# Moving the shift of the sample caches from ScalarE's DMA queue in the mixer phase to GpSimd's in the projection phase

## The chip, the cores and the metric

The kernel runs on one core of a Trainium2 chip. A time is the device time of one execution in microseconds (us). The kernel before was run three times, and its median stands for it. One further number, the span, is what the profiler sees from the first to the last instruction of the profiled execution.

## The reference, cut to what matters

One layer of a hybrid decoder: an RMSNorm, one input projection, a gated delta rule (4 heads) beside a dilated sliding-window attention (8 heads), an output projection, a final RMSNorm. It is computed for a prompt of 2048 tokens and for 8 samples of 4 new tokens each. The samples bring caches of 2048 rows of keys and of values; each row has 8 x 64 floats, 2 KB. What the change touches is only this piece of the result:

```
k_ext = jnp.concatenate([k_win.astype(x.dtype), kb], axis=1)
v_ext = jnp.concatenate([v_win.astype(x.dtype), vb], axis=1)
...
keep = k_win.shape[1]
new_k, new_v = k_ext[:, -keep:], v_ext[:, -keep:]
```

For each sample the new cache is the old one without its first 4 rows, and the 4 new rows behind it. So rows 4 to 2047 of 16 caches (8 samples, keys and values) are copied from device memory to device memory, shifted by 4 rows: 2044 rows, 4088 KB each, 65.4 MB in all as the change's side of it counts them (584 KB x 112). Nothing in the kernel reads that copy. The 4 new rows are written elsewhere, in the sample phase.

## The kernel before, in words

The kernel is five phases behind one another, each closed by a barrier of all engines (`in_phase`): `project`, `gates`, `mixers`, `sample`, `output`. Engines run their own programs and meet at semaphores.

**project** (from the start to about 960 us). After the norm and the turning of x, a loop over `j` (4 rounds) goes through 8 kinds of columns (q, k, v, za, wq, wk, wv, zb); a kind of one round is a tile `t = 8 j + y`, 32 in all, and one more short one behind them. A tile is four products, chunks `c` of 512 tokens, each of 24 matmuls into its own bank `pj[c]`; each product raises `pj_done` by one. Around it:

- SyncE (SP) issues every DMA. After the first product of tile t (and 16 small matmuls for the samples) it loads the weights of tile t + 2 (L155) and then stores the results: L167 (turned tiles), L179 (`sil`), L182 (`zr`), L186 and L188 (`hi` and `lo` of wq and wk).
- ScalarE (ACT) begins its tile with the high half of the next tile's weights (`split`, L363), for which it waits for the load, and then empties the banks. `hi`, `lo`, `zr` and the turned tile have two buffers each, so chunk c waits until the store of chunk c - 2 has landed, as here:

```
act.wait_ge(hi_stored[c % 2], 16 * (2 * (2 * j + (kind == "wk")) + c // 2) + 16)
```

- VectorE (DVE) makes the low half of the weights (L464), the short convolution (L472, L475), `lo` (L494) and the copies of turned tiles (L503).
- The tensor engine (PE) waits for a bank (`pj_free[c]`) and for the weights, and two chunks behind a product it runs a small step (`post`) on what ACT and DVE made of it.
- GpSimd (POOL) takes part in the norm only; then it sets `raw_head` and has nothing more to do until the barrier.

**mixers** (about 1010 to 1985 us). The order of its steps is written out by `head_order()` (a list `BODY` for two heads, repeated in a loop over `i`, 4 rounds) and each engine walks through the same list. For each of 16 blocks `qb` of a head there are the steps score (PE), mask and maximum (DVE L1256, L1260), `exp` (ACT L1171), `turn` (PE L1111 transposes, ACT L1177 copies), mix (PE L1119), norm (DVE L1269), flip (PE L1106) and gate; the steps of the delta rule are woven in. ACT also issues the shift of the caches: it is cut into 7 pieces of 292 rows per cache, one piece in front of the first turn of each of the blocks 1 to 14, keys first. At its end ACT waits until all 112 pieces have landed. SP loads the operands of the head after next while a head runs.

Of the kernel before, what the change touches and what calls it, by code (L numbers as in the profile page):

```python
# [16 lines left out]
DEC_BATCH = 8  # L17
DEC_SEQ = 4
NS = DEC_BATCH * DEC_SEQ
PAST = 2048  # L20
# [11 lines left out]
CHUNK = 512  # L32
NCH = SEQ // CHUNK
NT = SEQ // P
PIECES = 7
PIECE = (PAST - DEC_SEQ) // PIECES


KINDS = ("q", "k", "v", "za", "wq", "wk", "wv", "zb")
# [10 lines left out]
def flat(t):  # L50
    return t.rearrange("p a b -> p (a b)")
# [15 lines left out]
def project(nc, env, D):  # L67

    with ExitStack() as ctx:
        sb = lambda n, s, d=F32: ctx.enter_context(nc.sbuf_tensor(n, s, d))  # L70
        ps = lambda n: ctx.enter_context(nc.psum_tensor(n, [P, CHUNK], F32))
        sem = env.sem
# [36 lines left out]
        w_hi_done, w_lo_done, pj_done, sam_mm, sam_row_done, sam_turned, sam_free = (  # L109
            sem(n) for n in ("w_hi_done", "w_lo_done", "pj_done", "sam_mm", "sam_row_done", "sam_turned", "sam_free"))  # L110
# [3 lines left out]
        sil_stored = [sem(f"sil_stored{c}") for c in range(NCH)]  # L114
        tok_stored, hi_stored, lo_stored, z_stored = ([sem(f"{n}{s}") for s in range(2)] for n in ("tok_stored", "hi_stored", "lo_stored", "z_stored"))
        seen = sem("seen")
        tail_done, tail_stored = sem("tail_done"), sem("tail_stored")
        raw_head, ab_evac, ab_turned = sem("raw_head"), sem("ab_evac"), sem("ab_turned")
        block = ctx.enter_context(nc.Block())

# [89 lines left out]
        @block.gpsimd  # L210
        def _(pool):
            pool.memset(ident[:], 0.0).then_inc(ident_set, 1)
            pool.memset(ones[:], 1.0).then_inc(ones_done, 1)
            pool.wait_ge(ident_set, 1)
            pool.affine_select(out=ident[:], in_=ident[:], compare_op=ALU.not_equal, fill=1.0, base=0,
                               pattern=[[-1, P]], channel_multiplier=1).then_inc(ident_done, 1)
            pool.sem_inc(hT_lo_done, TMP_CREDIT)

            def h_low(n, rows, cols):

                for b in range(2):
                    pool.wait_ge(hT_hi_done, 2 * n + b + 1)
                    ks = slice(4 * b, 4 * b + 4)
                    t = tmp[:, b, 0:4 * rows].rearrange("p (k t) -> p k t", k=4)
                    pool.tensor_tensor(hT_lo[:, ks, cols], t, hT_hi[:, ks, cols].bitcast(F32), ALU.subtract).then_inc(hT_lo_done, 1)

            with pool.Fori(0, NT) as n:
                h_low(n, P, bass.ds(P * n, P))
            pool.memset(raw[:, 0:TAIL], 0.0).then_inc(raw_head, 1)

        @block.tensor
        def _(pe):
# [566 lines left out]
def turned_bank(step):  # L799

    k = TURNS.index(step)
    before = TURNS[k - 2]
    number = GROUPS_BEFORE[before[1]] + before[2] if before[0] == "turn" else before[1]
    return k % 2, before[0], number, k < 2
# [50 lines left out]
def mixers(nc, env, D):  # L855

    with ExitStack() as ctx:
        sem = env.sem
# [23 lines left out]
        head_stored = [sem(f"head_stored{e}") for e in range(2)]  # L882
        chunk_stored = [sem(f"chunk_stored{e}") for e in range(2)]
        delta_stored = sem("delta_stored")
        shifted = sem("shifted")
        O_CREDIT, S_CREDIT, PT_CREDIT = 2, 2, 4
        block = ctx.enter_context(nc.Block())

# [3 lines left out]
        @block.sync  # L892
        def _(sp):
            load_head = lambda h, e: load_head_from(sp, D, env, h, e)
            load_chunk = lambda c, e: load_chunk_from(sp, D, env, c, e)

            def store(i, e, load):

                h = 2 * i + e
                for u in range(2):  # L900
                    c = 2 * h + u
                    sp.wait_ge(S["gated_a"], c + 2)
                    sp.sem_inc(S["seen"], 1)
                    sp.dma_start(D.mix[0:QK_W, bass.ds(P * c, P)].rearrange("(h p) t -> p h t", p=P), za[u][:]).then_inc(chunk_stored[u], 16)
                    if load or e == 0:
                        sp.wait_ge(chunk_stored[u], 16 * h + 16)
                        load_chunk(c + 2, u)
                sp.wait_ge(S["o_gated"], NT + NT * (h + 1))
                sp.sem_inc(S["seen"], 1)
                sp.dma_start(D.mix[bass.ds(HD * h + QK_W, HD), :], zb[e][:]).then_inc(head_stored[e], 16)  # L910
                if load:
                    sp.wait_ge(head_stored[e], 16 * i + 16)
                    load_head(h + 2, e)

            with sp.Fori(0, SW_HEADS // 2 - 1) as i:
                for e in range(2):
                    store(i, e, True)
            for e in range(2):
                store(SW_HEADS // 2 - 1, e, False)
            sp.wait_ge(S["state_made"], NT + 1)  # L920
            sp.dma_start(D.new_delta.rearrange("h k v -> k h v"), state[:]).then_inc(delta_stored, 16)
            sp.wait_ge(delta_stored, 16)
            for e in range(2):
                sp.wait_ge(head_stored[e], 16 * SW_HEADS // 2)
                sp.wait_ge(chunk_stored[e], 16 * NT // 2)
# [12 lines left out]
        def col(t, c, h):  # L938
            return t[:, bass.ds(c, 1), h]
# [182 lines left out]
        @block.scalar  # L1122
        def _(act):
            act.sem_inc(S["turned_out"], NG)
            for n in "decay_exp tl_made o1_made oss_made".split():
                act.sem_inc(S[n], 1)

            def delta(c, u, step):
                if step == "decay":
                    act.wait_ge(S["decay_mm"], c + 2)  # L1130
                    act.wait_ge(S["attn_made"], c + 1)
                    act.activation(flat(dec[:]), d_ps[0][:], ACT.Exp).then_inc(S["decay_exp"], 1)
                elif step == "pairs_t":
                    act.wait_ge(S["pairs_mm"], c + 2)
                    act.activation(flat(tl[:]), d_ps[0][:], ACT.Copy).then_inc(S["tl_made"], 1)
                elif step == "state":
                    act.wait_ge(S["ks_mm"], 2 * c + 2)
                    act.wait_ge(S["ors_b"], c + 1)
                    for h in range(H):
                        ins = act.activation(o1[:, h, :], d_ps[0][:, P * h:P * h + P], ACT.Copy, scale=col(E.egc, c, h))  # L1140
                    ins.then_inc(S["o1_made"], 1)
                elif step == "update":
                    act.wait_ge(S["oo_made"], c + 2)
                    for h in range(H):
                        ins = act.activation(o1[:, h, :], oo[:, h, :], ACT.Square, accum_out=oss[:, h:h + 1])
                    ins.then_inc(S["oss_made"], 1)

            def shift(b, old, new, piece):
                rows = slice(PIECE * piece, PIECE * piece + PIECE)
                after = slice(PIECE * piece + DEC_SEQ, PIECE * piece + PIECE + DEC_SEQ)  # L1150
                act.dma_start(new[bass.ds(b, 1), rows, :], old[bass.ds(b, 1), after, :]).then_inc(shifted, 16)

            with act.Fori(0, SW_HEADS // 2) as i:
                for e, step, *a in BODY:
                    hh = 2 * i + e
                    if step == "delta":
                        name, u = a
                        delta(4 * i + 2 * e + u, u, name)
                        continue
                    qb = a[0]  # L1160
                    if step == "turn" and a[1] == 0 and 1 <= qb <= PIECES:
                        shift(hh, D.cache_k, D.out_k, qb - 1)
                    if step == "turn" and a[1] == 0 and PIECES < qb <= 2 * PIECES:
                        shift(hh, D.cache_v, D.out_v, qb - 1 - PIECES)
                    if step == "exp":
                        g = a[1]
                        if g == 0:
                            act.wait_ge(S["max"], NT * hh + qb + 1)
                            act.wait_ge(S["linv"], NT * hh + qb + 1)
                        x = sc[:, qb % 2, CHUNK * g:P * min(GROUP * g + GROUP, qb + 1)]  # L1170
                        act.activation(x, x, ACT.Exp, bias=nmax[:, qb % 2:qb % 2 + 1], accum_out=lsum[:, qb % 4, g:g + 1]).then_inc(S["exped"], 1)  # L1171
                    elif step == "turn":
                        n = GROUPS_BEFORE[qb] + a[1]
                        w = P * min(GROUP, qb + 1 - GROUP * a[1])
                        act.wait_ge(S["turned"], NG * hh + NG + n + 1)
                        act.wait_ge(S["mixed"], NG * hh + n + 1)
                        act.activation(pt[:, n % 4, 0:w], pt_ps[turned_bank((step, qb, *a[1:]))[0]][:, 0:w], ACT.Copy).then_inc(S["turned_out"], 1)  # L1177
            act.wait_ge(shifted, 16 * 2 * PIECES * DEC_BATCH)

        @block.vector  # L1180
        def _(dve):
# [853 lines left out]
```

## Time and profile before

| | |
|---|---|
| device time, median of 3 runs | 2425.31 us (2425.25 to 2426.96) |
| profiled execution, its own time | 2426.96 us |
| its span | 2425.2 us |
| PE busy | 2194.0 us (90%) |
| DVE, ACT, POOL busy | 933.8, 772.2, 305.6 us |
| moved by DMA | 274.14 MB, of it 67.01 MB by ACT's queue |
| mean granted TensorE clock | 0.953 of full |

The profile shows when each engine was busy, what it waited for when it was not, and how long each DMA took from its issue until it landed. A share in "busy" says where an engine is used, and only the waits say what the time hangs on.

### The profile page before, as it was taken

To read this page: it belongs to the slowest core of one execution; us is meant where nothing else is said; L and a number is where in the kernel's file an instruction comes from. 1 tells how busy PE (TensorE), PEld (TensorE's weight loads), DVE (VectorE), ACT (ScalarE), POOL (GpSimd) and SP (SyncE) were. 2 spreads that over 40 slices of the span, in tenths; PEclk is the share of its full clock that TensorE was granted. 3 is DMA by queue.
4 is the path that set the end of the run, shared out by engine and by line. 5 is a ranking of instruction groups with operands and counts; after the bars stand their busy time and mean duration, and the time that the engine had idled before them with its cause. 6 is when DMAs were issued, how large, how long until landed. Compare 5 with 4: busy or idle time off the path is not lost. (4 is left out here: it accounts for less than half of the span.)

```text
span 2425.2 us, 40402 instructions
## 1 busy us (share of the span) xinstructions
PE 2194.0 (90%) x13254; PEld 1807.8 (75%) x13254; DVE 933.8 (39%) x2542; ACT 772.2 (32%) x1793; POOL 305.6 (13%) x316
## 2 busy tenths in 40 slices
PE   4899999999999995299989998999899976999997
PEld 2688888888888882198979897989798974556664
DVE  5541142134114210454545454545454543222221
ACT  5421131122122111244435443544354432122221
POOL 4200000000000000211111111111111114111110
PEclk9999999999999997599999999999999985999999
DMA  4223323322332335933635363535352225455551
GB/s 130 59 78 97 77 71 83 89 73 79 101 76 63 87 87 50 244 106 97 174 105 166 99 172 102 169 104 167 109 162 95 85 67 155 146 159 164 165 152 55
DMA packets 199865, 274.14 MB, mean 113 GB/s; under 512 B 38772, under 2 KB 161140, under 8 KB 190212
## 3 DMA queue, kind: packets, MB, share of 16 engines
q1 hardware_dynamic: 188852, 204.74, 31.6%
q10 hardware_dynamic: 10832, 67.01, 8.3%
q8 instruction: 110, 1.80, 0.3%
q14 instruction: 71, 0.58, 0.1%
HBM read 201.70 MB, written 136.87 MB: 140 GB/s over the span
## 5 line engine op out<-in xcount | busy, mean ns | idle before, releaser
L259 PE MATMUL pj<-hT_hi,w_hi 128*128 128x512 f32 (+1 forms) x1056 | 423.8, 401 | 21.0 <-DVE w_lo L464 21.0
L260 PE MATMUL pj<-hT_lo,w_hi 128*128 128x512 f32 (+1 forms) x1056 | 413.5, 392 | 0.0
L261 PE MATMUL pj<-hT_hi,w_lo 128*128 128x512 f32 (+1 forms) x1056 | 413.3, 391 | 0.0
L1177 ACT ACTIVATE pt<-pt_ps 128x512 f32<-128x512 f32 (+2 forms) x320 | 170.9, 534 | 423.7 <-PE pt_ps L1111 421.0
L1119 PEld LDWEIGHTS o_ps<-vt,pt 128*128 128x128 f32 x2176 | 282.1, 192 | 19.1 <-issue 8.1
L1119 PE MATMUL o_ps<-vt,pt 128*128 128x64 f32 x2176 | 281.5, 269 | 0.0
L1256 DVE CUSTOM_DVE_ANT_0 sc<-s_ps,win 128x512 f32<-128x512 f32 (+2 forms) x320 | 193.0, 610 | 173.8 <-PE s_ps L1095 137.3
L259 PEld LDWEIGHTS pj<-hT_hi,w_hi 128*128 128x128 f32 (+1 forms) x1056 | 195.8, 185 | 66.9 <-DVE w_lo L464 18.8
L261 PEld LDWEIGHTS pj<-hT_hi,w_lo 128*128 128x128 f32 (+1 forms) x1056 | 195.8, 185 | 46.8 <-issue 1.2
L260 PEld LDWEIGHTS pj<-hT_lo,w_hi 128*128 128x128 f32 (+1 forms) x1056 | 196.1, 186 | 41.7 <-issue 0.9
L1171 ACT ACTIVATE sc<-sc,nmax 128x512 f32<-128x512 f32 (+2 forms) x320 | 207.8, 650 | 36.2 <-DVE nmax L1260 36.2
L1094 PE MATMUL s_ps<-kh,qs 128*128 128x512 f32 (+2 forms) x320 | 147.8, 462 | 50.7 <-issue 50.7
L1111 PE MATMUL pt_ps<-ident,sc 128*128 128x128 f32 x1088 | 177.8, 279 | 10.8 <-ACT sc L1171 10.8
L1111 PEld LDWEIGHTS pt_ps<-ident,sc 128*128 128x128 f32 x1088 | 131.8, 152 | 21.0 <-issue 17.1
L1046 PE MATMUL d_ps<-d_tt,cross 128*128 128x64 f32 x768 | 140.5, 275 | 0.0
L1045 PE MATMUL d_ps<-cross,d_tt 128*128 128x64 f32 x640 | 121.5, 271 | 0.0
L1095 PE MATMUL s_ps<-kl,qs 128*128 128x512 f32 (+2 forms) x320 | 119.4, 379 | 0.0
L1742 PE MATMUL y_bank<-wo_hi,mh 128*128 128x512 f32 (+1 forms) x272 | 111.6, 410 | 6.3 <-POOL ml L1727 5.3
L1046 PEld LDWEIGHTS d_ps<-d_tt,cross 128*128 128x128 f32 x768 | 112.7, 192 | 0.0
L588 POOL IOTA dist<- 128x656 int32 x1 | 0.7, 679 | 882.9 <-POOLq L1978 882.9
L475 DVE SCALAR_TENSOR_TENSOR acc<-raw,conv_wt,acc 128x512 f32<-128x512 f32 x144 | 108.3, 752 | 9.1 <-DVE acc L472 0.3
L1743 PE MATMUL y_bank<-wo_lo,mh 128*128 128x512 f32 (+1 forms) x272 | 107.2, 394 | 0.0
(356 smaller groups left out, 3167.1 us busy)
## 6 DMA issues: line engine op xcount, KB each, us to landing
out_dram<-in_cache_k_win_dram ACTq DMA_DIRECT2D x56, 584.0 KB, 7.1
out_dram<-in_cache_v_win_dram ACTq DMA_DIRECT2D x56, 584.0 KB, 4.2
w_raw<-in_w_in_dram SPq DMA_DIRECT2D x35, 512.0 KB, 7.1
qk_ch<-sil SPq DMA_DIRECT2D x32, 256.0 KB, 2.4
z_ch<-xr SPq DMA_DIRECT2D x32, 256.0 KB, 2.4
wqk<-hi SPq DMA_DIRECT2D x32, 256.0 KB, 3.0
wqk<-lo SPq DMA_DIRECT2D x32, 256.0 KB, 3.0
out_dram<-xr SPq DMA_DIRECT2D x32, 256.0 KB, 2.8
```

Of the source, the lines that this page charges most:

```text
L259: pe.matmul(out, w_hi[s][:, k, 0:m], hT_hi[:, k, cols], start=(k == 0), stop=False)
L260: pe.matmul(out, w_hi[s][:, k, 0:m], hT_lo[:, k, cols], start=False, stop=False)
L261: mm = pe.matmul(out, w_lo[s][:, k, 0:m], hT_hi[:, k, cols], start=False, stop=(k == KT - 1))
L1045: pe.matmul(d_ps[0][:, 64 * h:64 * h + 64], tt[:, h, :], blocks(x, l, 0)[:, h], start=True, stop=True)
L1046: mm = pe.matmul(d_ps[0][:, 256 + 64 * h:256 + 64 * h + 64], x[:, h, :], blocks(tt[:], l, 1)[:, h], start=True, stop=True)
L1094: pe.matmul(s_ps[n % 2][:, 0:w], q, kh[e][:, ks], start=True, stop=False)
L1095: pe.matmul(s_ps[n % 2][:, 0:w], q, kl[e][:, ks], start=False, stop=True).then_inc(S["scores"], 1)
L1111: mm = pe.transpose(pt_ps[s][:, P * (b % GROUP):P * (b % GROUP) + P], sc[:, qb % 2, P * b:P * b + P], ident[:])
L1119: mm = pe.matmul(o_ps[qb % 2][:, 0:HD], pt[:, n % 4, P * (b % GROUP):P * (b % GROUP) + P], vt[e][:, b, :], start=(b == 0), stop=(b == qb))
L1171: act.activation(x, x, ACT.Exp, bias=nmax[:, qb % 2:qb % 2 + 1], accum_out=lsum[:, qb % 4, g:g + 1]).then_inc(S["exped"], 1)
L1177: act.activation(pt[:, n % 4, 0:w], pt_ps[turned_bank((step, qb, *a[1:]))[0]][:, 0:w], ACT.Copy).then_inc(S["turned_out"], 1)
L1256: dve.tensor_tensor_reduce(sc[:, s, CHUNK * g:CHUNK * g + w], s_ps[n % 2][:, 0:w], E.win[:, at:at + w], SCALE, -3.0e38, ALU.add, ALU.max, ...
```

## The change

The shift leaves ACT's program in `mixers` and goes into POOL's program in `project`. There a loop over the 8 samples waits for the first product of every fourth tile (`pj_done >= 16 b + 1`) and then issues two DMAs, the keys and the values of sample b, each whole: 16 DMAs of 4088 KB instead of 112 of 584 KB. POOL waits for all of them before the barrier at the end of `project`; ACT's wait at the end of `mixers` goes.

```
-PIECES = 7
-PIECE = (PAST - DEC_SEQ) // PIECES
...
+            with pool.Fori(0, DEC_BATCH) as b:
+                pool.wait_ge(pj_done, 16 * b + 1)
+                pool.sem_inc(seen, 1)
+                for old, new in ((D.cache_k, D.out_k), (D.cache_v, D.out_v)):
+                    pool.dma_start(new[bass.ds(b, 1), 0:PAST - DEC_SEQ, :], old[bass.ds(b, 1), DEC_SEQ:PAST, :]).then_inc(shifted, 16)
+            pool.wait_ge(shifted, 16 * 2 * DEC_BATCH)
...
-            def shift(b, old, new, piece):
-                rows = slice(PIECE * piece, PIECE * piece + PIECE)
-                after = slice(PIECE * piece + DEC_SEQ, PIECE * piece + PIECE + DEC_SEQ)
-                act.dma_start(new[bass.ds(b, 1), rows, :], old[bass.ds(b, 1), after, :]).then_inc(shifted, 16)
...
-                    if step == "turn" and a[1] == 0 and 1 <= qb <= PIECES:
-                        shift(hh, D.cache_k, D.out_k, qb - 1)
-                    if step == "turn" and a[1] == 0 and PIECES < qb <= 2 * PIECES:
-                        shift(hh, D.cache_v, D.out_v, qb - 1 - PIECES)
...
-            act.wait_ge(shifted, 16 * 2 * PIECES * DEC_BATCH)
```

## Rows read from the trace of the kernel before

**Rows 1.** The page: shares and clock in 40 slices.

```profile
PE 2194.0 (90%) x13254; PEld 1807.8 (75%) x13254; DVE 933.8 (39%) x2542; ACT 772.2 (32%) x1793; POOL 305.6 (13%) x316
...
PE   4899999999999995299989998999899976999997
```

**Rows 2.** Windows of the projection and mixer loops: us, engines' busy time, clock, DMA share, GB/s.

```profile
95.00:930.00 835.00, 822.02 (x4073) 673.53 (x4071) 233.68 (x359) 181.78 (x325) 0.00 (x0) 0.99 0.31 82
1080.00:1985.00 905.00, 844.08 (x6683) 791.75 (x6681) 465.96 (x1638) 405.65 (x1104) 157.46 (x179) 0.97 0.43 126
```

**Rows 3.** All waits of PE, 95 to 940 us: total, times, longest.

```profile
PE pj L259 <- DVE w_lo L464: 18.3, 1, 18.3
```

**Rows 4.** SP's timeline: weight loads of tiles 0, 1, 8, 9, 28.

```profile
91.48 0.38 SPq L155 DMA_DIRECT2D w_raw<-in_w_in_dram  x1
117.54 0.41 SPq L155 DMA_DIRECT2D w_raw<-in_w_in_dram  x1
...
299.71 0.40 SPq L155 DMA_DIRECT2D w_raw<-in_w_in_dram  x1
325.76 0.41 SPq L155 DMA_DIRECT2D w_raw<-in_w_in_dram  x1
...
823.94 0.41 SPq L155 DMA_DIRECT2D w_raw<-in_w_in_dram  x1
```

**Rows 5.** DMA page: queues (packets, MB, share), issues by line (KB, median landing).

```profile
q1 hardware_dynamic: 188852, 204.74, 31.6%
q10 hardware_dynamic: 10832, 67.01, 8.3%
...
w_raw<-in_w_in_dram SPq DMA_DIRECT2D x35, 512.0 KB, 7.1
...
wqk<-hi SPq DMA_DIRECT2D x32, 256.0 KB, 3.0
```

**Rows 6.** Line 1151, the shift: its instructions on ACT's queue (min/median/max ns).

```profile
L1151 ACTq MOVE out_dram<-in_cache_k_win_dram x112: 29/29/38, 1018.1 to 1890.8; - x112
...
L1151 ACTq FUSED_REGOPS  x56: 55/55/60, 1018.0 to 1890.6; - x56
L1151 ACTq DMA_DIRECT2D out_dram<-in_cache_k_win_dram x56: 527/528/669, 1018.2 to 1890.8; - x56
```

**Rows 7.** Waits of PE and ACT, 1080 to 1985 us.

```profile
PE pt_ps L1106 <- DVE ob L1269: 22.2, 21, 1.5
PE s_ps L1094 <- issue: 12.2, 3, 4.1
PE pt_ps L1106 <- issue: 11.8, 8, 1.5
PE pt_ps L1111 <- ACT sc L1171: 8.6, 14, 1.0
...
ACT pt L1177 <- issue: 2.3, 9, 0.4
```

**Rows 8.** Timeline where a head begins, ACT and its queue.

```profile
1264.08 0.54 ACTq L1151 DMA_DIRECT2D out_dram<-in_cache_k_win_dram  x1
1264.80 0.49 ACT L1177 ACTIVATE pt<-pt_ps 128x384 f32<-128x384 f32 x1 [0.35 <-issue]
```

**Rows 9.** DMA in 1400 to 1490 us, where 9 shift pieces are issued.

```profile
q10 hardware_dynamic: 320, 5.98, 19.4%
...
out_dram<-in_cache_v_win_dram ACTq DMA_DIRECT2D x7, 584.0 KB, 4.4
```

**Rows 10.** Loads of kh: 955 to 1000 us (no shift), 1505 to 1535 us (six pieces).

```profile
kh<-wqk SPq DMA_DIRECT2D x4, 512.0 KB, 12.3
...
kh<-wqk SPq DMA_DIRECT2D x2, 512.0 KB, 12.2
```

**Rows 11.** The end of a tile's first product, the weight load, the split that reads it.

```profile
531.78 0.39 PE L261 MATMUL pj<-hT_hi,w_lo 128*128 128x512 f32 x1
...
534.20 0.41 SPq L155 DMA_DIRECT2D w_raw<-in_w_in_dram  x1
...
559.13 1.04 ACT L363 ACTIVATE w_hi<-w_raw 128x1024 fp32r<-128x1024 f32 x1
```

**Rows 12.** A late store of hi: issue, PE around it, ACT's wait; PE's end.

```profile
199.68 0.43 SPq L186 DMA_DIRECT2D wqk<-hi  x1
...
209.62 0.39 PE L261 MATMUL pj<-hT_hi,w_lo 128*128 128x512 f32 x1
...
211.21 0.60 ACT L406 ACTIVATE hi<-pj 128x512 fp32r<-128x512 f32 x1 [6.00 <-DMA wqk<-hi]
...
959.22 0.40 PE L261 MATMUL pj<-hT_hi,w_lo 128*8 128x512 f32 x1
```

**Rows 13.** Landing of the first weight load (L155 in 88 to 116 us).

```profile
DMA to landing us min/median/max: 19.4/19.4/19.4
```

**Rows 14.** POOL's wait from the norm to the next phase.

```profile
POOL dist L588 <- POOLq L1978: 882.9, 1, 882.9
```

More of the change, by code:

```diff
@@ L116, in project @@
         seen = sem("seen")
-        tail_done, tail_stored = sem("tail_done"), sem("tail_stored")
+        shifted, tail_done, tail_stored = sem("shifted"), sem("tail_done"), sem("tail_stored")
         raw_head, ab_evac, ab_turned = sem("raw_head"), sem("ab_evac"), sem("ab_turned")
@@ L884, in mixers @@
         delta_stored = sem("delta_stored")
-        shifted = sem("shifted")
         O_CREDIT, S_CREDIT, PT_CREDIT = 2, 2, 4
```

## The prediction

> **What bounds the kernel now.** I read the page's slices first, to see where PE is full and where it is not; then the windows of the two loops that the change touches; then PE's waits in each of them, since they say what a change there could give back; then the DMA views, for what the moved transfers cost and what they could disturb.
>
> PE is busy 90% of the span [rows 1]. In the loop of `project` it is the only thing that counts: 822.02 us busy of 835 between 95 and 930 us, and in that stretch and a little beyond it waited once, 18.3 us, at the tail behind the last short tile [rows 2, 3]. So tiles come at PE's own pace: the load in tile 0 is issued at 91.48 us and that in tile 8 at 299.71 us, 208.2 us for eight, and in both rounds the second tile comes 26.06 and 26.05 us behind the first [rows 4]. In the mixer loop PE is busy 844.08 us of 905 [rows 2]. Its idle time there stands in four rows: 22.2 us for VectorE's scaled output, 12.2 us in three places at a loop's return, 11.8 us at the end of heads, 8.6 us for ScalarE's exp [rows 7]. No DMA is among them, in either loop.
>
> So both the stretch that the shift leaves and the one that it enters are held by PE. The change adds no work to PE and takes none away. What it could move are waits.
>
> **What leaves the mixers.** Each of 112 pieces costs ACT's sequencer 528 ns of DMA issue, 55 ns of register work and two moves of 29 ns [rows 6]: 0.64 us, 72 us in all. What of that lies on PE's path?
>
> - ACT's arithmetic is 405.65 us of 905 [rows 2]; with 72 us of issues it is still about half free, and an issue runs while an exp before it is still being worked off. Where the copy behind an issue did come late, the wait is charged to issue: 2.3 us in 9 places over the whole loop, at most 0.4 us each [rows 7]. One such place is the third block of a head: the issue at 1264.08 us takes 0.54 us and the copy of `pt` starts 0.35 us late [rows 8].
> - PE waits for ACT only 8.6 us in 14 places, and always for an exp (L1171), never for that copy (L1177) [rows 7]. A piece stands in front of a turn, so it can delay the copy directly and the exp only through it.
> - The transfers themselves: the head operands that share the engines with them land no later for it. `kh` takes 12.3 us where no shift is under way and 12.2 us where six pieces are issued [rows 10], and they are needed a whole head later.
>
> The gain lies between 0 and 2.3 us, and I take 0, because what is late (the copy) is not what PE waits for. ACT's wait at the end of the phase is for pieces of which the last is block 14 of the last head; no wait for them shows.
>
> The Trainium skill ("DMA: Bandwidth & Descriptors", "Issuing engines are not separate DMA queues") says that issuing from another engine saves only the sequencer's time, since all transfers run on the same 16 engines. By it the gain is at most those same 72 us of a queue that is not the bound; the row says how little of it surfaces.
>
> **What enters the projection: volume.** 16 DMAs of 4088 KB, two at a time. The old pieces took 8.3% of 16 engines over 2425.2 us [rows 5], 201 us for all, so a pair (an eighth) is 25.2 us of all 16 engines. The upper bound is 14 pieces one behind the other at their landing of 4.4 us [rows 9], 62 us. A piece does run on all engines: nine issued in 90 us, with one begun before, leave 320 packets and 5.98 MB, 10 x 16 of data and 10 x 16 small ones that signal the end [rows 9]. The whole cache rows are just as contiguous, so I expect the same spread. The pairs come (823.94 - 91.48) / 7 = 104.6 us apart [rows 4], so each is through before the next by either bound. The DMA share of the stretch goes from 0.31 [rows 2] to about 0.31 + 25.2/104.6 = 0.55.
>
> **The issues.** POOL stands idle for 882.9 us [rows 14], so it can wait and issue for nothing. Behind its waits nothing is queued but the barrier. What an issue from POOL costs is not in this trace; by ACT's row it is 0.5 us, and if it were ten times that, 16 of them would be 84 us in 882.9. I take 0.
>
> **The barrier.** The last pair is released by the first product of tile 28. Such a product ends 2.0 us before its tile's load (531.78 + 0.39 to 534.20) [rows 11], so this is at 821.9 us; PE's last product ends at about 959.6 us [rows 4, 12]. That leaves 138 us for 25 to 62 us. Cost 0.
>
> **The transfers beside it.** This is the only real question. A pair starts just when SP issues a weight load (every fourth tile: q and wq), and beside stores.
>
> - The weight load takes 7.1 us [rows 5] and is read 24.9 us after its issue (534.20 to 559.13) [rows 11]. It may land 17.8 us later than now before ACT waits. That is not only arithmetic: the load in tile 0 took 19.4 us and the next tile came no later than it does in the other rounds [rows 4, 13].
> - A store of `hi` takes 3.0 us [rows 5] and its buffer is wanted about 10.2 us after its issue, when the product two chunks on is done (199.68 to about 209.9 us). One store did land late: ACT got on at 211.21 us, 1.3 us behind the product, and PE lost nothing [rows 3, 12]. (The 6.00 us in the row count from the end of ACT's work before; 4.7 of them it would have waited for PE anyway.)
> - How much longer do these get? If the two queues share the engines evenly, a transfer takes about twice its time: 14 and 6 us, both inside 24.9 and 10.2. The nearest row is kinder still (12.3 against 12.2 us), but it has single pieces of 1.8 us with gaps, not 25 us without one.
>
> With even sharing the cost is 0. At the other end the pair goes first and SP gets nothing for 25.2 us. The load, issued 2.0 us behind the pair, then lands 25.2 - 2.0 + 7.1 = 30.3 us after its issue, 5.4 us too late for ACT; the first store of `hi`, issued 0.6 us after the load, lands 25.2 - 2.6 + 3.0 = 25.6 us after its issue, 15.4 us late. How much PE sees of it: lateness of 1.3 us is shown to cost nothing; beyond that there is cover by the construction, since PE comes back to a bank only a tile (26.1 us) later, less one chunk of 6.5 us. With the shown cover alone, a q tile loses 4.1 us and a wq tile 14.1, four each: 73 us. With the banks' cover of 19.6 us the wq tiles lose nothing, and I leave the q tiles their 4.1, since a late split holds up the new weights too: 16 us. So the cost is 0 to 73 us; I take 0, by the nearest row.
>
> The Trainium skill (the same page, "Queues, rings and completion order") states that an engine goes round the queues packet by packet. Were the turns short, that is the even sharing; but with large packets on one side and 512 B rows on the other it speaks for the starved case. No row here has a long backlog on both queues, so none decides between the two.
>
> **The sum.** The profiled execution took 2426.96 us, its span 2425.2. Mixers -0 (to -2.3), projection +0 (to +73): 2426.96 us for such an execution. It is the slowest of three, 1.65 us above the median, so against the median the forecast is 2425.3 us.
>
> **The rivals.**
>
> A, the projection's transfers are starved (slower). Mechanism and place: during a pair, SP's weight load and stores stand behind it, ACT gets to its split or to `hi` late, and PE stalls once in each of the q and wq tiles. It decides from a landing of about 26 us for a weight load (24.9 + 1.3), and for a store of `hi` somewhere between 11.5 us (10.2 + 1.3) and 30 us (10.2 + 19.6). For it: the load is issued at the very moment of the pair, and no row shows SP under a 25 us block. Against it: rows 10 and 13. Price 16 us by the banks' cover, 2441 us; up to 73, 2498 us.
>
> B, the mixers gain (faster). At each of 8 head starts PE is not yet full, and up to five pieces fall there. If each puts the chain back by the 0.35 us of rows 8, 8 x 5 x 0.35 = 14 us come back: 2411 us. For it: PE's 22.2 us of waits for VectorE lie there too, and VectorE depends on exps. Against it: the total of ACT's waits charged to issue is 2.3 us [rows 7].
>
> C, the copy is slow from POOL's queue. If it ran on so few engines that 65.4 MB took longer than the 870 us from the first pair to the end of `project` (below 75 GB/s), the barrier would wait: at 60 GB/s 1090 us, 220 us more, 2645 us. Against it: the pieces' spread over all 16 engines [rows 9]. For it: only that no POOL transfer is in the trace.
>
> **How the numbers follow.** Chances: no change 0.58, A 0.27, B 0.10, C 0.05. The measurement tells a change from none at about 0.2%, 4.9 us. A falls into slower but for a little that stays below 5 us, C into slower, B into faster: faster 0.10, same 0.59, slower 0.31. The likeliest case alone is 2421 to 2429 us. The range: down to 2418, half of B's way, which leaves out less than 1 in 10; up to 2455 us, which holds A with its banks' cover and nearly twice that price, and leaves out its far end and C.
>
> **What would show it.** In the changed trace: ACT's queue without L1151 and the four wait rows of PE in the mixers as they are (if B, the 22.2 us row shrinks); POOL issuing 16 DMAs about 104.6 us apart pairwise, DMA share near 0.55 in 95 to 930 us; the loads of tiles 0 and 8 still 208.2 us apart, and L155 landing at 10 to 15 us in q and wq tiles. If A, that distance grows and ACT's split and `hi` wait for DMAs; if C, POOL's wait for `shifted` ends the phase. I am wrong if a long copy holds the engines against small packets, or if POOL's DMAs behave otherwise than those of SP and ACT.

## The result and the profile after

The changed kernel takes 2517.65 us (median of 4 runs, 2516.11 to 2519.95), the kernel before beside it 2425.89 us: a ratio of 1.0376, 95% interval 1.0361 to 1.0391. That is 92 us slower, outside the range, and on the side of rival A beyond its price. The profiled execution has a span of 2518.4 us, 93.2 more than before.

**Where the time went.** POOL's first instruction of the phase `gates` comes 88.2 us later (first row below; before, the wait of [rows 14] ended at 963.17 us). Of the other 5 us some 3 arise at the start of the mixer phase and 2 in the output phase. First the timeline of POOL in the changed kernel at that place, then its windows of the projection and the mixer loop, which answer to [rows 2]; like the window there, the first one ends 13 us behind the last product of the loop.

```profile
1051.39 0.68 POOL L594 IOTA dist<- 128x656 int32 x1 [149.53 <-POOLq L1973]
```

```profile
95.00:1020.00 925.00, 842.51 (x4072) 687.07 (x4070) 233.27 (x359) 180.62 (x324) 7.73 (x14) 0.95 0.49 144
1171.00:2076.00 905.00, 844.63 (x6675) 793.26 (x6674) 465.59 (x1636) 403.90 (x1103) 157.74 (x179) 0.96 0.24 59
```

The mixer loop is what it was: 844.63 us of PE in 905, against 844.08, with the DMA share down from 0.43 to 0.24. In the projection PE now has gaps, and it is also busy for 20.5 us more with the same work (842.51 against 822.02), at a mean granted clock of 0.95 instead of 0.99. The waits of PE in that window stood at none before, up to the tail [rows 3]; now:

```profile
PE p_sam L273 <- ACT sam L382: 45.4, 4, 14.8
PE p_ssq L283 <- DVE ssq L505: 24.0, 4, 9.9
```

Eight waits, 69.4 us: one for each of the eight pairs of copies, four in the tiles behind wq, four in those behind q. With the 20.5 us of the slower clock they make 89.9 us, just what the load of the short last tile has moved against the kernel before (1008.12 against 918.25 us); the tail of the phase gives 1.7 of them back. SP's weight loads, which show the pace of the tiles, answer to [rows 4]:

```profile
91.13 0.38 SPq L153 DMA_DIRECT2D w_raw<-in_w_in_dram  x1
117.19 3.02 SPq L153 DMA_DIRECT2D w_raw<-in_w_in_dram  x1
...
329.01 0.40 SPq L153 DMA_DIRECT2D w_raw<-in_w_in_dram  x1
355.07 1.68 SPq L153 DMA_DIRECT2D w_raw<-in_w_in_dram  x1
```

From tile 0 to tile 8 it is now 237.9 us instead of 208.2. Tile by tile, all intervals between loads are as before within 0.6 us, but for one behind each pair: 13.1, 10.1, 7.7 and 5.2 us more behind q (rounds 1 to 4 of the loop), 16.6, 12.6, 12.1 and 11.2 us more behind wq.

**What happens at one pair.** The timeline of all queues and engines at the second pair (tile 4, wq):

```profile
210.63 0.50 POOL L234 DMA_DIRECT2D out_dram<-in_cache_k_win_dram  x1 [119.31 <-PE pj L267]
211.22 0.50 POOL L234 DMA_DIRECT2D out_dram<-in_cache_v_win_dram  x1
211.83 0.41 SPq L153 DMA_DIRECT2D w_raw<-in_w_in_dram  x1
212.43 0.71 SPq L184 DMA_DIRECT2D wqk<-hi  x1
213.32 8.32 SPq L186 DMA_DIRECT2D wqk<-lo  x1
...
222.50 13.47 SPq L186 DMA_DIRECT2D wqk<-lo  x1
...
248.12 0.60 ACT L412 ACTIVATE hi<-pj 128x512 fp32r<-128x512 f32 x1 [30.15 <-DMA wqk<-hi]
248.61 0.19 ACT L382 ACTIVATE sam<-p_sam 128x32 f32 x1
...
248.85 3.62 PE L273 MATMUL p_sam<-w_raw,h_sam 128*32 128x128 f32 x16 [14.80 <-ACT sam L382]
```

The two copies land 15.8 and 27.4 us after their issue, so they hold the engines for 28 us. The load, issued 1.2 us behind them, lands after 35.0 us:

```profile
DMA to landing us min/median/max: 35.0/35.0/35.0
```

and the store of `hi` after 35.5 us. The third chunk's product was done at about 222.7 us; ACT could write `hi` again at 248.12, 25.4 us late. PE ran on until 234.05 us and then stood for 14.80 us. This pair is the worst of the four in the wq tiles: at the others ACT is 21.4, 20.9 and 20.1 us late and PE stands for 10.8, 10.3 and 9.5 us, while it runs on for the same 11.4 us at all four. PE did not stand for its bank, but for `sam`, a copy of 128 x 32 numbers that takes 0.19 us and stands behind the late `hi` in ACT's program. SP's queue is held up in yet another way: its two issues of `lo` take 8.32 and 13.47 us, against 2.44 us for the longest in the kernel before. The store and the load that ACT waits for had been issued ahead of them; why an issue takes so long here no run shows.

In the DMA page the same transfers stand so, against [rows 5]; the share of the copies is what I had reckoned with, and the median of the weight loads hides the eight that land after 29.8 to 36.7 us.

```profile
q0 software_dynamic: 1280, 66.98, 7.8%
...
out_dram<-in_cache_k_win_dram POOLq DMA_DIRECT2D x8, 4088.0 KB, 15.3
out_dram<-in_cache_v_win_dram POOLq DMA_DIRECT2D x8, 4088.0 KB, 27.7
w_raw<-in_w_in_dram SPq DMA_DIRECT2D x35, 512.0 KB, 9.6
...
wqk<-hi SPq DMA_DIRECT2D x32, 256.0 KB, 3.2
```

### The profile page after: what moved, and what is told of

Read it like the earlier page. It is cut to its first block and busy times, and to the rows that moved or that the text cites. A ratio compares the mean times of both kernels' runs of the same rounds, so it can differ in the third digit from the quotient of the medians.

```text
span 2518.4 us, 40099 instructions
## 1 busy us (share of the span) xinstructions
PE 2218.1 (88%) x13254; PEld 1826.2 (73%) x13254; DVE 933.1 (37%) x2542; ACT 770.4 (31%) x1793; POOL 315.0 (13%) x332
## 5 line engine op out<-in xcount | busy, mean ns | idle before, releaser
L1116 PE MATMUL pt_ps<-ident,sc 128*128 128x128 f32 x1088 | 179.1, 281 | 11.3 <-ACT sc L1167 11.2
L470 DVE TENSOR_TENSOR w_lo<-w_raw,w_hi 128x1024 fp32r<-128x1024 f32 x34 | 42.0, 1234 | 183.2 <-ACT w_hi L369 183.2
L273 PE MATMUL p_sam<-w_raw,h_sam 128*32 128x128 f32 (+1 forms) x528 | 69.3, 289 | 45.4 <-ACT sam L382 45.4
## 6 DMA issues: line engine op xcount, KB each, us to landing
out_dram<-in_cache_k_win_dram POOLq DMA_DIRECT2D x8, 4088.0 KB, 15.3
out_dram<-in_cache_v_win_dram POOLq DMA_DIRECT2D x8, 4088.0 KB, 27.7
```

The lines of the kernel that those rows point to most:

```text
L1116: mm = pe.transpose(pt_ps[s][:, P * (b % GROUP):P * (b % GROUP) + P], sc[:, qb % 2, P * b:P * b + P], ident[:])
```

## The experiments

The theory ("block"): while a pair has the 16 engines, SP's transfers stand; they come some 30 us late, ACT and VectorE wait for them, and PE for what is queued behind those waits. The rivals: the new queue is the cause; the volume in this phase is; the packet's size is; or the banks pass on ACT's lateness, not the queue behind it. All kernels but the last are the changed one with one edit; the one with the split moved has that of `sam_early` too.

**No shift at all.**

```diff
-            with pool.Fori(0, DEC_BATCH) as b:
...
-            pool.wait_ge(shifted, 16 * 2 * DEC_BATCH)
```

> The changed kernel without the shift in either phase: rows 0 to 2043 of the sample caches are not copied (left out). Block theory (SP's transfers stand behind a pair of 4088 KB copies): all of the 88 us of the projection come back, first loads of tiles 0 and 8 again 208.2 us apart. It also measures what the shift costs in the mixers of the kernel before: if nothing, as I forecast, 2425 us within 2; if rival B holds (14 us at the head starts), 2411 us.

2426.77 us, ratio 0.9993 (0.9984 to 1.0002). So the shift cost the kernel before nothing that can be measured in the mixers, and rival B is out. The waits of PE in the loop of the mixers are those of [rows 7], although the 112 issues are gone from ACT's queue. The row to compare is the one that ends at ACT:

```profile
PE pt_ps L1110 <- ACT sc L1161: 8.6, 14, 1.0
```

**The same bytes from the same queue, spread.**

```diff
+            with pool.Fori(0, DEC_BATCH) as b:
+                for n in range(2 * PIECES):
+                    old, new = ((D.cache_k, D.out_k), (D.cache_v, D.out_v))[n // PIECES]
+                    r = PIECE * (n % PIECES)
+                    pool.wait_ge(pj_done, 16 * b + n + 1)
+                    pool.sem_inc(seen, 1)
+                    pool.dma_start(new[bass.ds(b, 1), r:r + PIECE, :], old[bass.ds(b, 1), r + DEC_SEQ:r + DEC_SEQ + PIECE, :]).then_inc(shifted, 16)
```

> The changed kernel, but POOL issues 112 pieces of 584 KB, one behind each product, instead of 16 whole caches in pairs. Same queue, same bytes, same phase. Block theory: a piece holds the engines some 2 us at a time, against a slack of 7 us for a store and 18 us for a weight load: no wait of ACT for a DMA above 3 us, the tiles at PE's pace, 2425 us within 5. Rival queue (a transfer issued by POOL disturbs, whatever its size): a loss of tens of us remains, about 2500 us. Rival traffic (65 MB more in this phase costs by its volume): likewise near 2500 us.

2426.97 us, ratio 0.9996 (0.9987 to 1.0005). The whole loss is gone, with the queue, the volume and the phase of the change. The landings of L153 in this kernel:

```profile
DMA to landing us min/median/max: 6.3/8.5/14.2
```

ACT did wait for DMAs, for `hi` once by the row's 9.3 us, more than the 3 us expected, and PE lost nothing.

**The same pieces, at once.**

```diff
+                pool.wait_ge(pj_done, 16 * b + 1)
+                pool.sem_inc(seen, 1)
+                for n in range(2 * PIECES):
...
+                    pool.dma_start(new[bass.ds(b, 1), r:r + PIECE, :], old[bass.ds(b, 1), r + DEC_SEQ:r + DEC_SEQ + PIECE, :]).then_inc(shifted, 16)
```

> The same 14 pieces of 584 KB, but all issued at once where the changed kernel issues its pair. Block theory by time: the engines are held just as long, 2517 us within 10. Rival packet size: if an engine goes round the queues packet by packet, packets of 37 KB in place of 65 KB let SP's packets in 14 times per pair instead of 8; SP's small packets (512 B to 2 KB) need 8 to 64 turns, so little is gained, 2500 to 2517 us. Near 2425 us would refute both: it would be something in the large descriptor itself.

2525.2 us, ratio 1.0408 (1.0392 to 1.0424). The loss is back in full, with copies of 584 KB in packets of 37 KB. It is the length of the block, not the size of a DMA.

**The whole caches from ACT's queue.**

```diff
+                        if c == 0 and y % 4 == 0:
+                            one = bass.ds(2 * j + y // 4, 1)
+                            for old, new in ((D.cache_k, D.out_k), (D.cache_v, D.out_v)):
+                                act.dma_start(new[one, 0:PAST - DEC_SEQ, :], old[one, DEC_SEQ:PAST, :]).then_inc(shifted, 16)
```

> The whole caches in pairs at the same products, but issued by ACT (two issues of 0.5 us before it empties the bank) and waited for by ACT at the end of the phase. Block theory: the same engines are held the same time, 2517 us within 15. Rival queue (POOL's transfers are taken first, or its descriptors are made in another way): the loss is gone or far smaller, below 2470 us.

2512.75 us, ratio 1.0354 (1.0338 to 1.0369). PE's two rows are nearly those of the change, so POOL's queue has no share in it that matters:

```profile
PE p_sam L267 <- ACT sam L376: 45.7, 4, 13.7
PE p_ssq L277 <- DVE ssq L504: 21.9, 4, 8.6
```

**One step of ACT moved.** Does the lateness pass through the banks, as I had reckoned, or through the small step behind it?

```diff
-                        if c == 3:
-                            act.wait_ge(sam_turned, t + 1)
...
                         act.wait_ge(pj_done, 4 * t + c + 1)
+                        if c == 2:
+                            act.wait_ge(sam_turned, t + 1)
```

> The changed kernel with one step of ACT moved: the copy of the samples' part (`sam`, which frees the bank that PE's next small product writes) stands ahead of the wait for the third chunk's store of hi instead of behind it. Nothing about the DMAs changes. Theory queue-behind (PE is stopped in the tiles after wq not by its own bank but by this small step, which stands behind ACT's wait for the DMA): PE then runs on until it needs the bank itself, 12 us later; the four waits of PE for `sam` (45.4 us in all) go, and with them most of the clock's loss there, 2517 us goes to 2465 within 12. Rival (ACT's lateness reaches PE by the banks anyway): a wait of the same size appears at the bank, 2510 us or more.

2498.32 us, ratio 1.0289 (1.0271 to 1.0307): 19 us less than the change, not 52. The wait for `sam` is gone, and one for the bank has taken its place:

```profile
PE p_ssq L283 <- DVE ssq L505: 26.9, 4, 10.5
PE pj L265 <- DVE lo L500: 21.5, 4, 7.9
```

45.4 us have become 21.5. Both of my readings were half right: the queue behind a wait stops PE first, but the bank of the third chunk is only one product behind it, not two as I had counted for the expectation. PE now runs on for 18.9 us past the third chunk's product, at all four pairs, instead of 11.4: the 7.5 us are the 16 small matmuls and one product. The row gave back 23.9 of 4 x 7.5 = 30 us, since `hi` itself was later here, by 3 us in all, and `lo` stands between it and the bank.

**And the split moved behind the first chunk,** on ACT and VectorE alike.

```diff
-                    split(t + 1, (y + 1) % 2)
                     for c in range(NCH):
+                        if c == 1:
+                            split(t + 1, (y + 1) % 2)
```

> As sam_early, and ACT and VectorE split the next tile's weights behind the first chunk of a tile instead of ahead of it, 6.5 us later. Theory queue-behind: the waits of PE for VectorE's `ssq` in the tiles after q (24.0 us in all) shrink to a few us, since the load that lands 30 to 37 us after its issue is then read 31 us after it: 2440 us within 10. Rival (the late stores of sil and hi hold ACT in these tiles, not the load): little beyond sam_early.

2472.97 us, ratio 1.0185 (1.0164 to 1.0205); 25 us less than sam_early, but above the 2450 us expected. The wait for `ssq` went from 26.9 to 7.5 us, so in the tiles behind q the late weight load was what held PE, through VectorE's queue. What remains is the bank and, new, ACT's wait for the stores of `sil` (39.2 us in 4 places). The rows of PE:

```profile
PE pj L265 <- DVE lo L501: 21.7, 4, 8.1
...
PE p_ssq L283 <- DVE ssq L506: 7.5, 3, 3.7
```

**Smaller packets.** A packet is what an engine moves in one piece.

```diff
-                    pool.dma_start(new[bass.ds(b, 1), 0:PAST - DEC_SEQ, :], old[bass.ds(b, 1), DEC_SEQ:PAST, :]).then_inc(shifted, 16)
+                    by_row = lambda t, a: t[one, a:a + TILED, :].rearrange("a (m r) c -> (a r) m c", r=16)
+                    pool.dma_start(by_row(new, 0), by_row(old, DEC_SEQ)).then_inc(shifted, 16)
+                    pool.dma_start(new[one, TILED:PAST - DEC_SEQ, :], old[one, TILED + DEC_SEQ:PAST, :]).then_inc(shifted, 16)
```

> The changed kernel, the same pairs at the same places from POOL, but each cache goes in rows of 2 KB taken in an order that cannot be merged (16 x 127 rows, and the 12 left over in a small DMA), so packets of 2 KB instead of 65 KB. If the engines go round the queues packet by packet, SP's weight load needs 64 turns of some 0.1 us: it lands in 10 to 15 us, stores in 5, and PE loses nothing: 2427 us within 8. If a pair holds the engines whatever its packets are (by bytes or first come, first served), the loss stays: 2517 us within 15.

2477.77 us, ratio 1.0196 (1.0172 to 1.0220): between the two, so neither expectation held. The packets did not become 2 KB but about 4 KB (2.33 MB in 572 of them, below). The values now land 34.8 us after their issue instead of 27.7, the weight loads beside the pairs 26.3 to 31.5 us after theirs instead of 29.8 to 36.7. (At the fourth place POOL issued the values 23 us behind the keys, so that this was no pair; the load beside it took 22.9 us.) PE's wait for `sam` went from 45.4 to 36.6 us and the one for `ssq` from 24.0 to 7.6, while ACT's wait for `hi` hardly shrinks (106.8 us before the edit):

```profile
ACT hi L416 <- DMA wqk<-hi: 98.0, 4, 28.0
```

The packets show by which rule an engine chooses between two backlogs. Queue q0 has the copies and q1 SP's transfers: packets, MB and share of the 16 engines' time, first of the change in 226 to 236 us, then of this kernel in 530 to 542 us.

```profile
q0 software_dynamic: 49, 3.20, 92.0%
q1 hardware_dynamic: 48, 0.02, 2.0%
...
q0 software_dynamic: 572, 2.33, 68.3%
q1 hardware_dynamic: 574, 0.29, 9.6%
```

The two queues take turns, one packet of each, in both kernels (in slices of 2 us from 226 us on: 11 and 10, 6 and 6, 15 and 15, 3 and 3, 14 and 14). That is even by count, and far from even by time: a packet of the change's copies has 65 KB and one of SP's loads 512 B. A weight load is 64 packets per engine and a pair has only 8 large ones, so during the pair the load gets about 8 of its 64 turns, and the rest behind it. With packets of 4 KB a turn of both took 12 x 16 / 572 = 0.34 us, so 64 turns are an estimated 21 us. The expectation had reckoned with some 0.1 us a turn, and this is most of the way from its 10 to 15 us to the measured 26 to 31.

**The two caches apart.**

```diff
-                pool.wait_ge(pj_done, 16 * b + 1)
...
+                for n, (old, new) in enumerate(((D.cache_k, D.out_k), (D.cache_v, D.out_v))):
+                    pool.wait_ge(pj_done, 16 * b + 8 * n + 1)
```

> The changed kernel with the keys released at the products 16 b + 1 and the values at 16 b + 9, so one cache of 4088 KB every two tiles instead of two every four. Block theory: a single copy holds the engines some 13 to 16 us; a load or store issued at its start lands 20 to 24 us after its issue. For the load that is inside 24.9 us; the store of hi makes ACT 10 to 14 us late, and PE has about 11 us until it misses `sam`: 2425 to 2440 us, not half of the loss. Rival traffic (what counts is the volume in the phase): 2517 us.

2429.7 us, ratio 1.0012 (1.0003 to 1.0022). The same copies, each whole, and the loss is 3 us instead of 92. ACT still waits 59.6 us in 4 places for `hi`, the longest 17.9, and VectorE for stores too, but PE has a single wait of the new kind:

```profile
PE p_sam L273 <- ACT sam L382: 2.5, 1, 2.5
```

The landings of L153, now up to 24.7 us, stay inside the 24.9 us of [rows 11]:

```profile
DMA to landing us min/median/max: 5.8/12.4/24.7
```

**Four caches at once, half as often.**

```diff
+            with pool.Fori(0, DEC_BATCH // 2) as g:
+                pool.wait_ge(pj_done, 32 * g + 1)
```

> The changed kernel with four whole caches released together at every q tile (products 32 g + 1) and none at the wq tiles: the same 16 copies, twice as many at once, at half the places. Block theory: a block of some 60 us instead of 35; the 27 us more come on top of what a q tile loses now (9 us on average), four times, and PE's clock falls for longer: 4 x 36 + 10, so 2580 us within 25. Rival traffic or a fixed cost per copy: 2517 us or, since only the cheaper q tiles are hit, less, 2465 us.

2568.04 us, ratio 1.0581 (1.0564 to 1.0598), within the expected 25 us of 2580. The loads beside a copy land 57.0 to 62.2 us after their issue. All of it comes through the tiles behind q:

```profile
PE p_ssq L284 <- DVE ssq L506: 128.2, 4, 35.4
```

Twice the block made 32 us a place out of 6 (24.0 in 4), not twice as much: what counts is what sticks out over the cover.

**Other tiles.**

```diff
-                pool.wait_ge(pj_done, 16 * b + 1)
+                pool.wait_ge(pj_done, 16 * b + 9)
```

> The changed kernel with each pair released two tiles later, in the v and wv tiles (products 16 b + 9). Block theory: no tile is safe from a block of 35 us, since every tile has a weight load read 25 us after its issue, and here VectorE waits for the stores of turned tiles, of which each buffer is wanted two chunks later: 5 to 10 us a place, 2480 us within 25. If the loss comes only from the stores of hi and of sil that the q and wq tiles happen to have: 2440 us or less.

2503.01 us, ratio 1.0300 (1.0277 to 1.0322), just inside the expected 2480 within 25. Here it is the stores of turned tiles, of which VectorE waits for the older before it writes the next. So the v and wv tiles are no safe place for a pair either. The row of PE:

```profile
PE tp L294 <- DVE xr L509: 58.6, 8, 9.5
```

**The same pairs in the mixers.** This is the kernel before with its 14 pieces per head replaced.

```diff
-                    if step == "turn" and a[1] == 0 and 1 <= qb <= PIECES:
-                        shift(hh, D.cache_k, D.out_k, qb - 1)
...
+                    if step == "turn" and qb == 1:
+                        for old, new in ((D.cache_k, D.out_k), (D.cache_v, D.out_v)):
+                            act.dma_start(new[bass.ds(hh, 1), 0:PAST - DEC_SEQ, :], old[bass.ds(hh, 1), DEC_SEQ:PAST, :]).then_inc(shifted, 16)
```

> The kernel before, but each head issues its two whole caches (4088 KB each, from ACT) together at its second block instead of 14 pieces. The same pair of large copies as in the change, in the other phase. Block theory: what a block costs is set by the slack of the transfers beside it; here operands are loaded a head ahead (115 us) and chunks some 60 us, more than a block of 35 us: 2427 us within 5. Rival (a pair of whole caches costs wherever it stands, through HBM, instruction fetches or the operands): 8 places at 10 us or more, 2500 us.

2427.12 us, ratio 1.0001 (0.9992 to 1.0010). The DMA view of its stretch 1133 to 1175 us shows the same block: copies at 18.4 and 30.3 us, and `ktok`, which SP loads beside them, at 28.6 us against its usual 4 to 7.

```profile
out_dram<-in_cache_k_win_dram ACTq DMA_DIRECT2D x1, 4088.0 KB, 18.4
out_dram<-in_cache_v_win_dram ACTq DMA_DIRECT2D x1, 4088.0 KB, 30.3
...
ktok<-k_tok SPq DMA_DIRECT2D x1, 256.0 KB, 28.6
```

PE waits for none of it: its four rows in that loop are 22.4, 12.3, 11.8 and 8.3 us, those of [rows 7]. A chunk is loaded some 60 us ahead and a head's operands a whole head ahead. So a block costs by what the transfers beside it have as slack, and not by itself.

## Why the prediction was wrong

**What bounds the kernel:** right, and it held: PE in both loops.

**What leaves the mixers, 0 of a possible 2.3 us:** right. The kernel without any shift is no faster (0.9993), and the wait rows of [rows 7] do not change.

**Volume, issues, barrier:** right in what they cost. POOL's issues take 0.50 to 0.76 us each, the pairs hold the engines for 28 to 30 us (25.2 to 62 forecast), the copies' share is 7.8% of the span, and the last pair is issued at 901 us, 150 us ahead of the barrier. The spread over all engines held too, so rival C did not come. The distance of the pairs, 104.6 us, became 113 to 121 us and the DMA share 0.49 instead of 0.55, both mostly by the loss itself.

**The transfers beside it, taken as shared evenly, cost 0:** this is the step that failed. I took 0 "by the nearest row", the loads of `kh` that landed after 12.2 us with six pieces about as after 12.3 us without [rows 10]. Those were pieces of 1.8 us with gaps. With a pair the loads land 29.8 to 36.7 us after their issue instead of 7, which is the starved end of my own two bounds (30.3 us) and beyond. The queues do share evenly, but by packets, 49 against 48, and a packet of the copies has 65 KB. The row was the nearest by kind of transfer, but not by what decides, how long the engines are held without a gap; spread_pieces and burst_pieces, which differ in nothing else, are 98 us apart.

**The size of rival A** was wrong as well, 16 us by the banks' cover where 92 were measured, and it had set my upper end. Three terms did it.

- The store of `hi` was to be 15.4 us late; it was 20.1 to 25.4. I had let it go ahead right behind the pair, but it stands in SP's own backlog behind the weight load, issued 0.6 us before it, which by itself takes 7 us, and the pair holds the engines for 28 to 30 us, not 25.2.
- The cover was to be 19.6 us, since PE comes back to its bank only then. It was 11.4 us (222.7 to 234.05), because the small step that frees the samples' bank is queued behind the waiting one on ACT. I had listed what waits for the DMA and what PE needs from that instruction, but not the instructions behind it. sam_early shows that step to be worth 19 us. With it moved the bank does stop PE, and at 18.9 us: the 19.6 us were right for the bank, but something else came first.
- A q tile was to lose 4.1 us, from a load 5.4 us too late. The loads in these tiles landed 30.1 to 36.7 us after their issue (36.7 in tile 0, where it had been 19.4), 5.2 to 11.8 us too late, and the tiles lost 5.2 to 13.1 us each.

With the measured lateness and cover the wq tiles come out right: 25.4 - 11.4 = 14.0 us, against a wait of 14.80. The price "up to 73" is close to the 69.4 us of PE's eight waits by luck: it had set a cover of 1.3 us against too small a lateness. And it lacked a term altogether, which is the clock: PE was busy 20.5 us longer for the same work.

**Rival B** did not come: no_shift. Its premise, that the late copy in each head's first blocks puts the chain back, does not hold: without the issues PE's rows are the same.

**The signs I had named** did tell it: the distance of tiles 0 and 8 grew, and the split and `hi` wait for DMAs.

The Trainium skill ("DMA: Bandwidth & Descriptors", "Queues, rings and completion order") states that an engine goes round its queues packet by packet. The traces agree, 49 packets to 48 and 572 to 574. With a packet of 65 KB on one side and of 512 B on the other, this is the starved case, as the prediction had said of large packets before it took the other end.

The Trainium skill ("DMA: Bandwidth & Descriptors", "Issuing engines are not separate DMA queues") says that issuing from another engine saves only the sequencer's time. The runs agree: act_queue and the change differ by 5 us of the 92, no_shift and the kernel before by nothing.

## What to carry to other kernels

A background copy that nobody waits for still has a price: while it holds the DMA engines without a gap, a transfer beside it gets one small packet for each large one of the copy, and in effect lands behind it. Smaller packets soften this, here by about half of the loss, and do not end it. Compare that block, plus the issuing queue's own backlog, with the shortest slack among the transfers beside it, and cut or space the copy until it fits; here one copy of 4088 KB fits (3 us lost), two back to back do not (92 us), and 14 pieces spread out are free. And when a wait gets longer, follow the instructions queued behind it: the first of them that the bounding engine needs sets the cover.

## What the runs showed of the hardware

- A copy of 4088 KB from device memory to device memory lands after 15 us, two together after 28 us, from POOL's queue (15.3 and 27.7 us) as from ACT's (15.5 and 28.3 us).
- Beside two of them a load of 512 KB, usually 7 us, takes 30 to 37 us; beside four 57 to 62 us; beside one 17.5 to 24.7 us. With whole caches, in packets of 65 KB, it lands after the copies (1.6 to 8.2 us after a pair); with packets of about 4 KB it takes 26.3 to 31.5 us and lands before the last of them.
- An engine takes one packet from each of two queues with work in turn: 49 to 48 packets in 226 to 236 us of the change, 572 to 574 in 530 to 542 us of rows_2k. The copies had 92.0% of the engines' time in the first stretch and SP 2.0%.
- Beside a pair an issue of SP can itself take 7.6 to 14.6 us, where the longest of the same line took 2.44 us in the kernel before.
- With the eight stalls of PE, up to 14.8 us each, its mean granted clock in the window of the loop falls from 0.99 to 0.95, and the same work takes 20.5 us longer. Behind the stall that ends at 248.85 us the granted clock is 0.55 in 248 to 253 us, so mostly the lower of the two levels (1.2 and 2.4 GHz), against 1.00 in 226 to 234 us before it; the 16 small matmuls take 3.62 us there, and 1.93 us without a stall.
